# Halo tokens by columns, 1/rms applied after the projection, in an eight-core encoder layer

### What is the reference?

```
xn = x * rsqrt(mean(x*x) + 1e-6) * g_mix            # per token
z  = xn @ w_in                                      # b, c, h: 384 each; fourier 256; pool 384
y_a = b * (w0*u[t-1] + w1*u[t] + w2*u[t+1])         # u = c * h
y_b = real(fft2(fourier part, over tokens and head)) @ w_fourier
y_c = (windowed mean - value of the pool part, windows 2, 4, 8, 16) @ w_pool * scale
x = x + concat(y_a, y_b, y_c) @ w_out
x = x + (silu(xn2 @ w1) * (xn2 @ w3)) @ w2          # xn2 = rmsnorm(x, g_ffn)
return rmsnorm(x, g_final)
```

### What was edited?

- The halo tokens arrive as columns (`x_cols`, features on partitions), in four loads. The host repeats four tokens, so that there are 308 columns, and the two halves that the convolution needs lie a fixed step apart.
- ScalarE and VectorE scale them by g_mix and split them; 1/rms isn't applied. It is computed aside: squares, sums over the slices, a matmul with ones per token tile, a power, and a matmul with a diagonal matrix, which spreads 1/rms and its square over all partitions.
- VectorE applies 1/rms as pool features leave PSUM, 1/rms squared to c (so c times h is right), and 1/rms to the taps before b. The pool and c evacuations leave ScalarE.
- Convolution projections take 264 or 260 columns in place of 290 or 288.
- z(0), z(1) and z(2) run ahead of the first transform step, which is then followed by z(j+3). 24 in place of 6 matmuls without use stand at the start.
- Loads are reordered. The pool product moves ahead of the product that follows the transform. At the end the first rows are normed earlier and ScalarE does the last half.

```diff
+        def x_hi(k):                       # ScalarE
+            act.wait_ge(ext_ld[k // 2], 16)
...
+            nc.scalar.activation(xT_hi[:, k, :], x_raw[:, k, :], ACT.Copy, scale=g_col[:, k:k + 1]).then_inc(ehi, 1)
+        def x_squares():
+            for half in range(2):
+                k = slice(4 * half, 4 * half + 4)
+                nc.scalar.activation(sq[:, k, :], x_raw[:, k, :], ACT.Square, scale=D ** -0.5).then_inc(esq, 1)
+        def spread_rs():
+            act.wait_ge(ersb_mm, 1)
+            nc.scalar.activation(rs_b[:, :], rs_ps[:, 0:COLS], ACT.Copy).then_inc(ersb, 1)
+            nc.scalar.activation(rs2_b[:, :], rs_ps[:, 0:COLS], ACT.Square).then_inc(ersb, 1)
...
+        def x_lo(k):                       # VectorE
+            dve.wait_ge(ehi, k + 1)
+            nc.vector.scalar_tensor_tensor(out=xT_lo[:, k, :], in0=x_raw[:, k, :], scalar=g_col[:, k:k + 1],
+                                           in1=xT_hi[:, k, :].bitcast(F32), op0=ALU.mult, op1=ALU.subtract).then_inc(elo, 1)
+        def x_sum():
+            dve.wait_ge(esq, 2)
+            for n, k in enumerate((4, 2, 1)):
+                dve.wait_ge(eadd, n)
+                nc.vector.tensor_tensor(sq[:, 0:k, :], sq[:, 0:k, :], sq[:, k:2 * k, :], ALU.add).then_inc(eadd, 1)
...
+        def evacuate(i):
+            if kind == POOLZ:
...
+                nc.vector.tensor_tensor(pu[:, q, 0:DUP], z_bank(i)[:, 0:DUP], rs_b[:, 0:DUP], ALU.mult)
+                nc.vector.tensor_tensor(pu[:, q, DUP:EXT], z_bank(i)[:, DUP + 4:COLS], rs_b[:, DUP + 4:COLS], ALU.mult
+                                        ).then_inc(z_out, 1)
+            elif kind == CZ:
...
+                nc.vector.tensor_tensor(c_sb[:, :, :], z_bank(i), conv_cols(rs2_b[:, :], CZ), ALU.mult).then_inc(z_out, 1)
...
+                nc.vector.tensor_tensor(X[:, :, :], X[:, :, :], conv_cols(rs_b[:, :], BZ), ALU.mult).then_inc(tap_rs, 1)
...
+        for k in range(4):
+            x_lo(k)
         w_split(0)
+        for k in range(4, KT):
+            x_lo(k)
+        w_split(1)
+        x_sum()
+        x_mean()
+        w_split(2)
+        x_diag()
         fold_sum(0, 0)
...
-        ext_load(0)                        # the load queue
...
+        x_load(0)
+        x_load(1)
         w_load(0)
+        x_load(2)
+        x_load(3)
+        w_load(1)
         fold_load(0)
         trig_load(0)
+        w_load(2)
...
-        ext_turn(0)                        # TensorE
-        ext_turn(1)
-        ext_turn(2)
         z(0)
         z(1)
+        token_sums()
+        z(2)
+        spread_rs()
         for j in range(NF):
...
             transform(j)
-            z(j + 2)
-        z(10)
+            z(j + 3)
...
-        for n in range(2):                 # VectorE, the end
-            norm_halves(n, xm, rs_o, ors, g_fin, o_done)
+        residual(1, y_mm, y_done, (1,))
+        norm_half(0, 0)
         row_sum(ss_o, 1, OUT_SQ, osum)
+        norm_half(0, 1)
+        nc.vector.tensor_tensor(xm[:, 1, 512:D], xm[:, 1, 512:D], g_fin[:, 512:D], ALU.mult).then_inc(o_gain, 1)
+        norm_half(1, 0)
```

More of the change, by code:

```diff
@@ L49 @@
     _at += _n + 2 * HALO
-ET = -(-EXT // P)
-EROWS = [min(P, EXT - P * t) for t in range(ET)]
+DUP = PIECES[1][1] + PIECES[1][2] + 1
+DUP_OF = slice(PIECES[2][1] - 1, PIECES[2][1] + 3)
+COLS = EXT + 4
+EROWS = [min(P, COLS - P * t) for t in range(-(-COLS // P))]
+ET = len(EROWS)
+STEP = P + 2 * HALO
 POOLZ, CZ, HZ, BZ = "pool", "c", "h", "b"
@@ L56 @@
 NZ = len(Z)
[L57 to L60, removed]
+CW = P + 4
+BW = P + 2
+MW = EXT - 2 * HALO
 ZB = 4
@@ L73 @@
 EDGE = 8
+WARM = 24
 OUT_ROWS = (0, 1, 2, 5, 6, 7, 3, 4)
-FOLD_SQ = ET
+FOLD_SQ = 0
 MID_SQ = FOLD_SQ + 2 * NF
@@ L91 @@
 AT_XT = 100 * K + 256
-AT_W = 119 * K + 256
-AT_WF = 143 * K + 256
-AT_EXT = 159 * K + 256
+AT_W = 119 * K + 512
+AT_WF = 143 * K + 512
+AT_EXT = 159 * K + 512
 AT_RAW = 171 * K + 512
@@ L193, in program @@
     ps = m.stack.enter_context(nc.psum_tensor("ps", [P, 8, 512], F32))
-    ext_ld, fold_ld, w_ld = m.sems("ext_ld", ET), m.sems("fold_ld", XF), m.sems("w_ld", ZR)
+    ext_ld, fold_ld, w_ld = m.sems("ext_ld", 4), m.sems("fold_ld", XF), m.sems("w_ld", ZR)
     wf_ld, wo_ld, wp_ld = m.sems("wf_ld", FC), m.sems("wo_ld", KT), m.sem("wp_ld")
-    ident_ld, g_ld, gcol_ld, mixc_ld, conv_ld, tab_ld, xm_ld, gffn_ld, gfin_ld = (
-        m.sem(f"{n}_ld") for n in ("ident", "g", "gcol", "mixc", "conv", "tab", "xm", "gffn", "gfin"))
+    ident_ld, gcol_ld, mixc_ld, conv_ld, tab_ld, xm_ld, gffn_ld, gfin_ld = (
+        m.sem(f"{n}_ld") for n in ("ident", "gcol", "mixc", "conv", "tab", "xm", "gffn", "gfin"))
     trig_ld = m.sems("trig_ld", 3)
@@ L203, in program @@
     consts_set = m.sem("consts_set")
-    g_mm, ers, enorm, etr, ehi, elo = (m.sem(f"ext_{n}") for n in ("g", "rs", "norm", "tr", "hi", "lo"))
+    ehi, elo, esq, eadd, ess_mm, ess, ers, ediag, ersb_mm, ersb = (
+        m.sem(f"ext_{n}") for n in ("hi", "lo", "sq", "add", "ss_mm", "ss", "rs", "diag", "rsb_mm", "rsb"))
     squared = m.sem("squared")
@@ L208, in program @@
     trig_h, mix_mm, mix_h, mix_l = (m.sem(n) for n in ("trig_h", "mix_mm", "mix_h", "mix_l"))
-    whi, wlo, z_mm, z_act, z_dve = (m.sem(n) for n in ("whi", "wlo", "z_mm", "z_act", "z_dve"))
+    whi, wlo, z_mm, z_out = (m.sem(n) for n in ("whi", "wlo", "z_mm", "z_out"))
     wfg, wfh, wfl, wph, wpl, woh, wol = (m.sem(n) for n in ("wfg", "wfh", "wfl", "wph", "wpl", "woh", "wol"))
-    tap0, tap1, tap2, ysc_h, ysc_l = (
-        m.sem(f"conv_{n}") for n in ("tap0", "tap1", "tap2", "ys_h", "ys_l"))
+    tap0, tap1, tap2, tap_rs, ysc_h, ysc_l = (
+        m.sem(f"conv_{n}") for n in ("tap0", "tap1", "tap2", "rs", "ys_h", "ys_l"))
     sums, means, edges, pr_done, prh, prl, p_mm, ysp_h, ysp_l = (
@@ L222, in program, with conv_cols, z_bank @@
                                     "h_l", "down"))
-    y_mm, y_done, osum, ors, o_done = (m.sem(f"out_{n}") for n in ("mm", "y", "sum", "rs", "done"))
+    y_mm, y_done, osum, ors, o_done, o_gain, o_last = (m.sem(f"out_{n}") for n in ("mm", "y", "sum", "rs", "done", "gain", "last"))
     block = m.stack.enter_context(nc.Block())
[L228 to L236, removed]
+    def conv_cols(x, kind):
+        at, width = (HALO, BW) if kind == BZ else (HALO - 1, CW)
+        return x[..., at:at + 2 * STEP].rearrange("p (s c) -> p s c", s=2)[:, :, 0:width]
+    def z_bank(i):
+        kind = Z[i][0]
+        if kind == POOLZ:
+            return ps[:, ZB + i % 4, 0:COLS]
+        width = BW if kind == BZ else CW
+        return ps[:, ZB + i % 4, 0:2 * width].rearrange("p (s c) -> p s c", s=2)
     TRIG_FIRST = (0, 2, 4)
@@ L316, in w2_load @@
             sp.dma_start(w2_raw[f % 3][:, :], t["w2"][f]).then_inc(w2_ld[f % 3], 16)
-        ext_load(0)
[L319 to L322, removed]
+        x_load(0)
+        x_load(1)
         w_load(0)
+        x_load(2)
+        x_load(3)
+        w_load(1)
         fold_load(0)
         trig_load(0)
-        w_load(1)
+        w_load(2)
         fold_load(1)
-        w_load(2)
         trig_load(1)
+        w_load(3)
         fold_load(2)
-        w_load(3)
-        fold_load(3)
         trig_load(2)
@@ L347, in _ @@
         sp.dma_start(wp_raw[:, :, :], t["wp"].rearrange("p (k c) -> p k c", c=P)).then_inc(wp_ld, 16)
-        w_load(6)
+        w_load(7)
         fold_load(6)
-        w_load(7)
+        sp.dma_start(dft[:, :, :], t["dft"]).then_inc(mixc_ld, 16)
+        sp.dma_start(wf[:, :, :], t["w_fourier"]).then_inc(mixc_ld, 16)
+        w_load(8)
         fold_load(7)
         wo_load(0)
-        w_load(8)
+        w_load(9)
         wo_load(1)
         wo_load(2)
-        w_load(9)
+        w_load(10)
         wo_load(3)
-        w_load(10)
         sp.dma_start(tab[:, :, :, :], t["turn"].to_broadcast([P, 4, 2, P])).then_inc(tab_ld, 16)
@@ L368, in _ @@
         sp.dma_start(xm[:, :, :], t["x_own"].rearrange("(n p) d -> p n d", p=P)).then_inc(xm_ld, 16)
+        sp.wait_ge(pr_done, 1)
+        sp.wait_ge(mix_mm, 1)
+        sp.dma_start(g_ffn[:, :], t["g_ffn"].to_broadcast([P, D])).then_inc(gffn_ld, 16)
         sp.wait_ge(z_mm, NZ)
@@ L386, in _ @@
             w2_load(f)
-        for n in range(2):
[L388 to L391, removed]
+        for n, b in ((0, 0), (0, 1), (1, 0)):
+            cols = slice(b * 512, (b + 1) * 512)
+            sp.wait_ge(o_done, 2 * n + b + 1)
+            sp.dma_start(t["out"][n * P:(n + 1) * P, cols], xm[:, n, cols]).then_inc(out_st, 16)
         sp.wait_ge(out_st, 64)
@@ L419, in _ @@
         nc.gpsimd.memset(eps, EPS).then_inc(consts_set, 1)
[L420 to L424, removed]
+        pool.wait_ge(consts_set, 2)
+        pool.wait_ge(ess, 1)
+        nc.gpsimd.tensor_tensor(rs_e[:, :], ss_e[:, :], minus_half[:, 0:1].broadcast_to([P, ET]), ALU.pow).then_inc(ers, 1)
         for j in range(NF):
@@ L552, in mid_hi @@
                                      ).then_inc(xfh, 1)
+        act.dma_start(g_col[:, :], t["g_mix_col"]).then_inc(gcol_ld, 16)
```

(194 more changed lines are left out.)

108 lines of the change are left out of this document (48 added, 60 removed).

### What did one profiled run look like?

How to read it: one execution, slowest core, us unless ns; L and a number is a source line. 1 busy time by engine, 2 the same in 40 slices (tenths; PEclk the granted TensorE clock), 3 DMA queues, 4 the chain that set the end, 5 groups by cost and what they waited for, 6 DMA issues and landing times.

```text
span 321.8 us, 4089 instructions; the slowest of 8 cores (317.3 to 321.8 us)
## 1 busy us (share of the span) xinstructions
PE 301.9 (94%) x1609; PEld 250.9 (78%) x1609; DVE 204.2 (63%) x250; ACT 168.8 (52%) x257; POOL 16.1 (5%) x33
## 2 busy tenths in 40 slices
PE   8689978999999999899999999999999999999990
PEld 4587755766899887898888888888888888888880
DVE  0765556989786966767666666656566555555335
ACT  3667345795748333575644555455445555553231
POOL 1112112210000000000000000000000000000001
PEclk9999999999999999999999999999999999999997
DMA  6999899967844450816755445444544444510003
GB/s 191 265 299 299 254 329 306 326 210 254 281 196 176 207 196 2 303 64 259 269 216 198 195 171 184 175 183 179 180 173 181 180 182 182 205 53 0 0 2 130
DMA packets 15061, 61.58 MB, mean 191 GB/s; under 512 B 2193, under 2 KB 2577, under 8 KB 12226
## 3 DMA queue, kind: packets, MB, share of 16 engines
q1 hardware_dynamic: 15042, 61.32, 54.5%
HBM read 60.27 MB, written 1.05 MB: 191 GB/s over the span
## 4 chain that ended last, share of the span: by engine, by line
PE 75%; DMA 10%; DVE 7%; ACT 3%; issue 2%; POOL 1%; SPq 0%; DVEq 0%; ACTq 0%
PE ps L997 23%; PE ps L999 12%; PE ps L251 11%; PE ps L250 11%; PE ps L252 10%; DMA xfold<-in_x_fold 8%; PE ps L943 3%; PE ps L977 2%; DMA x_ext<-in_x_ext 2%; ACT junk L438 2%; DVE w_lo L246 1%; DVE eo L665 1%; PE ps L985 1%; PE ps L911 1%; DVE x_ext L644 1%
## 5 line engine op out<-in xcount | busy, mean ns | idle before, releaser
L246 DVE TENSOR_TENSOR w_lo<-w_raw,w_hi 128x1024 fp32r<-128x1024 f32 (+1 forms) x56 | 92.0, 1643 | 48.3 <-ACT w_hi L541 29.8
L997 PE MATMUL ps<-xf,w_hi 128*128 128x512 f32 x320 | 113.8, 398 | 0.0
L999 PE MATMUL ps<-xf,w_lo 128*128 128x256 f32 x320 | 89.8, 281 | 0.0
L997 PEld LDWEIGHTS ps<-xf,w_hi 128*128 128x128 f32 x320 | 60.1, 188 | 14.7
L999 PEld LDWEIGHTS ps<-xf,w_lo 128*128 128x128 f32 x320 | 60.4, 189 | 0.8
L627 ACT ACTIVATE g<-ps 128x256 f32<-128x256 f32 x44 | 16.3, 374 | 49.9 <-PE ps L999 48.5
L533 ACT ACTIVATE w_hi<-w_raw 128x2048 fp32r<-128x2048 f32 x22 | 41.9, 1902 | 0.0
L250 PE MATMUL ps<-xT_hi,w_hi 128*128 128x290 f32 (+2 forms) x96 | 31.9, 333 | 3.9 <-DVE w_lo L246 2.3
L250 PE MATMUL ps<-w_hi,h_hi 128*128 128x512 f32 x88 | 34.5, 392 | 0.0
L251 PE MATMUL ps<-w_lo,h_hi 128*128 128x512 f32 x88 | 34.5, 392 | 0.0
L252 PE MATMUL ps<-w_hi,h_lo 128*128 128x512 f32 x88 | 34.3, 389 | 0.0
(11 more groups left out here) (122 smaller groups left out, 378.1 us busy)
## 6 DMA issues: line engine op xcount, KB each, us to landing
w_raw<-in_w SPq DMA_DIRECT2D x22, 1024.0 KB, 6.1
w_raw<-in_w SPq DMA_DIRECT2D x22, 512.0 KB, 4.0
xfold<-in_x_fold SPq DMA_DIRECT2D x8, 1024.0 KB, 14.2
w_raw<-in_wz SPq DMA_DIRECT2D x12, 512.0 KB, 12.5
wo_raw<-in_wo SPq DMA_DIRECT2D x8, 512.0 KB, 9.6
x_ext<-in_x_ext SPq DMA_DIRECT2D x2, 512.0 KB, 5.3
wfour_raw<-in_wfour SPq DMA_DIRECT2D x2, 512.0 KB, 13.8
xm<-in_x_own SPq DMA_DIRECT2D x1, 1024.0 KB, 11.6
```

Source lines behind the costliest of these rows:

```text
L246: return nc.vector.tensor_tensor(out, whole, hi.bitcast(F32), ALU.subtract)
L997: nc.tensor.matmul(out.rearrange("p n q t -> p (n q t)"), hi[:, k, :], xf[:, k, :, :, :].rearrange("p n q t -> p (n q t)"), start=(k == 0) ...
L999: ins = nc.tensor.matmul(out[:, :, 0, :], lo[:, k, :], xf[:, k, :, 0, :], start=False, stop=(k == KT - 1))
```

### What were the times without the change?

| | |
|---|---|
| time, median of 3 runs | 323.03 us (321.47 to 338.14) |
| profiled execution | 323.56 us, span of the slowest core 321.8 us |
| spans of the 8 cores | 317.3 to 321.8 us |
| TensorE busy | 301.9 us, 94% |
| VectorE busy | 204.2 us, 63% |
| ScalarE busy | 168.8 us, 52% |
| GpSimd busy | 16.1 us, 5% |
| bytes moved | 61.58 MB, mean 191 GB/s |

### What was predicted before the run?

The prediction took TensorE to bound the kernel. Its terms, 4.8 + 2.5 + 2 - 2 + 1.5 = 8.8 us, brought 323.0 us to about 314.2 us, range 309.5 to 319.0.

### Faster or slower?

Slower: a run takes 4.5% more time than it did.

Slower by 4.5%: 335.79 us median (334.92 to 337.63, 4 runs) against 323.50 us for the kernel before on the same chip; ratio 1.045, 95% interval 1.035 to 1.055. The 338.14 us run of the kernel before is not in that ratio.

The account below looks back on a forecast made before the run.

Parts of the forecast that it names:

- all that the front gave back arrive at the end: Whole kernel: TensorE has work queued from about 70 us to the final norm, so time gained early shortens the total.
- the term for the clock: TensorE's clock over the whole kernel: the forecast's sum held no term for a change of it.
- The first transform starts near 24.3 us, with three projections done: 4.8 us of lead.: Start: first transform 1.5 us earlier than 25.84 us, with three projections done instead of two, a gain of 4.8 us.
- Fewer columns, 2.5 us.: Loop: nine projections narrowed from 290 and 288 to 264 and 260 columns save 9% of 3.3 us each, 2.5 us.
- Stalls in the loop, 2 us less: Loop: of 5 us of stalls from late data, the new load order and lead remove about 2 us.
- 2 us charged to VectorE: Loop: VectorE takes over pool and c evacuations and a 1/rms multiply, about 4 us of work, costing 2 us.
- The end, 1.5 us.: End: first rows' norms pulled ahead and the last half on ScalarE save 1.5 us.
- The rival named: Loop: VectorE frees PSUM banks late, eight iterations lose 1.5 us each, total 325 us; no chance of its own given.

### Why was the prediction wrong?

The forecast was 314.2 us, 8.8 us less than before. Measured: 335.8 us. Two steps failed: TensorE's clock was taken to stay as it had been, and the first transform was to start early.

**The main cause lay outside the sum.** The forecast let all that the front gave back arrive at the end, which holds only at an unchanged clock; the term for the clock, put at nothing, measured 17.9 us. In each of 11 launches of the changed kernel at least one pair of neighbouring cores had a mean granted clock under 0.93 (limited, below), and in the two traced launches of it such a pair ran at 0.81 of full clock for 160 us. Those cores took 333.1 us in the profiled launch, the others 315.2 us on average. What the change adds that brings this about, as far as the runs show, is 1.2 us in which TensorE idles just before the first transform, while ScalarE copies 1/rms twice and only then scales the transform's table. The gap is equally long on every core, so neighbours that reach it together go from idle to dense work together.

In five traced launches with a gap of 1.2 us or more there, 9 pairs started the transform within 1 us of each other and 8 of them were limited 4 to 5 us later; 11 pairs started further apart and none was. (The run with two projections ahead is counted apart. Its one pair within 1 us started the transform 0.9 us apart and was not limited there; both cores ran most of that transform at half clock. It was limited later, 4 us after both had resumed from another stall.) In five traced launches without the gap, or with one of 0.9 us, 13 pairs at full clock started within 1 us and none was limited in what followed; but four of the five were launches without any limited pair, which these kernels often have, so the counts over launches weigh more.

By intervention: with the gap taken away by moving one ScalarE instruction, or filled with useless matmuls, 8 of 44 pairs were limited instead of 22 of 44, and launches of 318.1, 320.0 and 321.9 us appeared. With 1.5 us of idle put into the kernel before, by a moved ScalarE instruction and two useless copies, 12 of 16 pairs were limited and it took 346.9 us, against 10 of 28 and 338.6 us without it on the same chip. With 0.9 us, on another chip, 3 of 40 were, against 16 of 52 without it. A gap of 1.2 us or more is thus shown to raise the share; that it is the only reason for the changed kernel's share is not shown, as the counts come from several chips, and in 8 of 11 launches without it a pair was limited still.

**What the verdict of 4.5% compares.** On the chip of the first timing three of four launches of the kernel before took 321.5 to 324.0 us and one 338.1. On three others it had a limited pair in 21 of 31 launches, with medians of 338.3 to 338.9 us; on the one of them where the changed kernel was run too, it took 336.3 us against 338.9, with 7 of 20 pairs limited against 16 of 52. So how far the change raises the share differs by chip, and 4.5% is the first chip's figure. With and without the limit the changed kernel's cores are about 4 us ahead (333.1 against 337.1 to 338.2 us; about 315.7 against 318.1 to 319.6 us); it is the limit's frequency that costs. No trace caught a limited pair of the kernel before; it too has shared stalls, of up to 2.3 us near 90 us.

**"The first transform starts near 24.3 us, with three projections done: 4.8 us of lead."** This step failed even at full clock. The free cores started it at 29.1 us on average, those of before at 26.1 us, so of a projection's 3.3 us only 0.3 us of lead was left. Projection 0 came at 11.2 us in the median (9.5 forecast). Projection 2 came at 20.5 to 24.2 us (20 forecast): on core 0 its weights' split could have begun at 20.3 us and began at 21.1, behind the mean of the squares on VectorE, a round trip through TensorE that the estimate by arriving weights had left out; on some cores the weights came late as well. Half clock during projection 2 on most cores, the spreading of 1/rms (1 us) and the gap (1.2 us) are the rest.

**Fewer columns, 2.5 us.** Held: from one transform's start to the next took 6.37 us instead of 6.62, 9 times 0.25 us = 2.2 us.

**Stalls in the loop, 2 us less, and 2 us charged to VectorE.** The two cancelled in the forecast, and the sum came near by that, not because both were right: the charge measured nothing (see the rival below), and the stalls shrank by 0.4 us. From transform 0 to the last projection's end took 57.6 us on free cores and 63.5 us before; one projection fewer (3.3) and the columns (2.2) leave 0.4 us. The 5 us of stalls were read on the slowest core alone, which took 67.7 us for this stretch; the other seven took 63.0 on average and had little to give.

**The end, 1.5 us.** Right mechanism, too large: 0.8 us, from 8.3 to 7.5 us between the start of the last matmul and the end. The product of the pool part, moved forward, gave 1.4 us, for which the sum had no term, and the output products took back 0.6. With the 2.9 us at the end of the loop that makes 4.5 us, half of the forecast.

**The rival named, evacuations that hold PSUM banks.** It did not come: TensorE waited for no evacuation up to 100 us, and VectorE was 8.93 us busy of 10 at 60 to 70 us, as before (9.02).

### What carries over to other kernels?

Where all cores run one program near full load, look at each core's granted clock first, and count over many launches how often it is limited before trusting a median. Here a new wait of fixed length ahead of dense matmuls came with a cost far above itself, so in an in-order engine's list put the work that releases TensorE ahead of work that doesn't. When small products are put between large ones, follow the round trip through the in-order queues: each may hold back a split that was ready.

### What did the runs show of the hardware?

The Trainium skill, "TensorE: Matmul & The Clock Gate", section "Seeing it yourself", describes a peak-current limiter that takes a whole die to 13/16 of the clock once a third core of it runs dense matmuls, and holds it while the load lasts. The level agrees (0.81); that two cores alone are taken, and that it ends under load, is what the runs show instead.

The same section says that operands of all ones do not trip the limiter. Consistent with it, 24 warm-up matmuls of ones in the kernel before left 2 of 32 pairs limited, though work on real data followed them.

The price is less than the clock's share. From transform 0 to the last transform's end limited cores took 56.8 us and free ones 50.0, and the feed-forward part, limited for its first third, 6.8 us more. A limited projection's matmuls started 0.135 us apart, free ones 0.122 us. Launches of 353 us and more had cores at a mean clock of 0.80 to 0.84, lower than one such stretch gives.

Shared idle time is not enough by itself. Between 8 and 120 us the eleven traces hold 54 moments at which both cores of a pair, not yet limited, resumed within 1 us of each other after 1.2 us of idle or more. In 34 of them a core ran at half clock at some time in the next 4 us (cores 0 and 1 of the changed kernel at 22.3 us are one, with 0.52 from 23.0 to 26.5 us on core 0), and none was limited. Of the 20 at full clock 10 were limited about 4 us after the later core resumed: 8 of 9 ahead of the first transform, 2 of 11 elsewhere.

Open: why 1.2 us of shared idle did it ahead of the first transform and 0.9 us did not, and why most such moments elsewhere passed without it.
